# Hybrid decoder layer on eight cores: order of the query projections, place of the sample's index scores, and place of one tile's heads and search

### Which function is being tuned?

```python
def index_scores(qi, wi, ki, q_pos, k_pos):
    dots = einsum("bthd,bld->bthl", qi, ki)                 # 16 index heads x 64
    s = einsum("bth,bthl->btl", wi, relu(dots))
    return where(k_pos <= q_pos, s, -inf)

def attn(q, k, v, qi, ki, wi):                              # 8 query heads x 128, 2 KV heads
    sc = index_scores(qi, wi, ki, ...)
    _, idx = top_k(sc, 256)                                 # 256 keys of each query
    return softmax(q . k[idx] * HEAD_DIM ** -0.5) @ v[idx]

def mixer_layer(x, pos, conv_buf, ...):
    p = split_proj(rmsnorm(x, norm_in) @ w_in)
    q = partial_rope(rmsnorm(p["q"], g_q), pos, 32); k = partial_rope(rmsnorm(p["k"], g_k), pos, 32)
    qi = partial_rope(p["q_idx"], pos, 16)                  # no norm
    ki = partial_rope(rmsnorm(p["k_idx"], g_kidx), pos, 16)
    attn = attn_fn(q, k, p["v"], qi, ki, p["w_idx"] / 32)
    conv = short_conv(p["c"] * p["h"], conv_buf, w_conv)    # depthwise, width 3
    mix = concat([attn * silu(p["z_attn"]), p["b"] * conv * silu(p["z_conv"])])
    return x + mix @ w_out, k, v, ki, new_buf
```

### What does the change do?

The two halves of the index queries are projected first and the attention queries after them. The sample's index scores (17 pieces and one for the weights) stand beside query jobs 15 to 34 instead of in the F part; they use banks 6 and 7, and the sample's index queries are laid out token by head instead of head by token. In the F part the sample's search, keys and values come at earlier groups and, for search and keys, closer together. All 24 heads items of p = 3 (1536 keys, three chunks) stand in the F part, as well as six instead of four items beyond the fixed ones; the search of p = 1, 2 and 3 is spread over units by a budget, with what doesn't fit left for the attention stage. There the slots of p are mixed with the heads of p + 4, each of the tiles p = 3 to 7 has scores and mask buffers of its own, and two waits on them are gone. An unused constant of 512 columns is no longer loaded.

```diff
+    T64 = sb([128, 8, 4], BF16)
-    Q64 = R6.sb([128, 2, 8, 2, 4], BF16)
+    Q64 = R6.sb([128, 2, 4, 8, 2], BF16)
-    ISA, ISB, ISC = [R2.sb([128, n], F32) for n in (1536, 2048, 1792)]
-    NBA, NBB, NBC = [R2.sb([128, n], BF16) for n in (1536, 2048, 1792)]
+    IS4, IS5, IS6, IS7 = [R2.sb([128, n], F32) for n in (2048, 1792, 1280, 768)]
+    NB3, NB4, NB5, NB6, NB7 = [R2.sb([128, n], BF16) for n in (1536, 2048, 1792, 1280, 768)]
...
-    qjobs = [(c, i) for c in range(4) for i in range(9)]
+    QC = (2, 3, 0, 1)
+    qjobs = [(c, i) for c in QC for i in (8, 0, 1, 2, 3, 4, 5, 6, 7)]
+    NI = 18
...
-    ITEMS += head_items(1) + head_items(2)
+    ITEMS += head_items(1) + head_items(2) + head_items(3)
     n_tail_items = len(ITEMS)
     for p in range(8):
-        hs = head_items(p + 3) if p + 3 < 8 else []
+        hs = head_items(p + 4) if p + 4 < 8 else []
...
-    n_ahead = 4
+    n_ahead = 6
     n_tail_items += n_ahead
...
-    at_index = spread_over(INDEX_PIECES, [3.7 + 1.0 * n_ for n_ in range(18)] + [21.7 + 1.34 * n_ for n_ in range(19)])
-    at_keys = spread_over(KEY_PIECES, [12.2, 16.5, 20.5, 24.2] + [26.5 + 2.2 * n_ for n_ in range(13)])
-    at_values = spread_over(VALUE_PIECES, [54.5 + 2.0 * n_ for n_ in range(19)])
+    n_in_q = 17
+    in_q = [("scores", j) for j in range(n_in_q)]
+    at_index = spread_over([pc for pc in INDEX_PIECES if pc not in in_q and pc[0] != "weights"],
+                           [2.0] + [3.0 + 0.95 * n_ for n_ in range(4)] + [7.0 + 1.05 * n_ for n_ in range(KS)])
+    at_keys = spread_over(KEY_PIECES, [3.4 + 1.7 * n_ for n_ in range(17)])
+    at_values = spread_over(VALUE_PIECES, [32.0 + 2.0 * n_ for n_ in range(19)])
+    at_job = [[] for _ in range(NQ)]
+    at_job[15].append(("weights", 0))
+    for j_ in range(n_in_q):
+        at_job[15 + (6 * j_) // 5].append(("scores", j_))
...
     for i_ in range(n_tail_items):
-        pos_ = i_ * (4 * (len(groups) - 2 - n_tail)) // n_tail_items
+        if i_ < n_tail_items - n_ahead:
+            pos_ = i_ * (4 * (len(groups) - 10 - n_tail)) // (n_tail_items - n_ahead)
+        else:
+            pos_ = 4 * (len(groups) - 10 - n_tail) + 32 * (i_ - n_tail_items + n_ahead) // n_ahead
         tail_at[n_tail + pos_ // 4][pos_ % 4].append(i_)
...
-    search_pieces = [("open", 1, 0)] + [("step", 1, k_) for k_ in range(KBIS)] + [("mask", 1, 0)]
-    first_u = groups[chunk0_group][0] + 1
-    for n_, piece_ in enumerate(search_pieces):
-        search_at[min(len(units) - 2, first_u + n_ * (len(units) - 1 - first_u) // len(search_pieces))].append(piece_)
-    search_at[len(units) - 1] = [("open", 2, 0)]
+    search_pieces = []
+    for p_ in range(1, 4):
+        last_ = max(i_ for i_, it_ in enumerate(ITEMS) if it_[0] == "heads" and it_[1] < 16 * chunk_base[p_ + 1])
+        ready_ = next(g_ for g_ in range(len(groups)) if last_ + 3 in sum(tail_at[g_], []))
+        cost_ = 256 * (TORD[p_] + 1) * 0.00104 + 0.75
+        search_pieces.append((groups[ready_][0] + 1, "open", p_, 0, 3.0))
+        search_pieces += [(0, "step", p_, k_, cost_) for k_ in range(KBIS)]
+        if p_ < 3:
+            search_pieces.append((0, "mask", p_, 0, 1.0))
+    credit = 0.0
+    for u_ in range(len(units)):
+        credit = min(credit, 0.0) + (2.2 if units[u_][0] == "hc" and units[u_][2] == 2 else 4.6)
+        while search_pieces and search_pieces[0][0] <= u_ and credit > 0.0:
+            search_at[u_].append(search_pieces[0][1:4])
+            credit -= search_pieces.pop(0)[4]
+    left_over = [pc_[1:4] for pc_ in search_pieces]
...
+            load_q(2)
+            g.wait_ge(s_xs, 17)
+            load_f(0)
+            load_f(1)
+            load_q(3)
...
@@ q_mm @@
+                for what, j in at_job[m]:
+                    sample_mm(what, j)
...
@@ sample_mm @@
                         for jj in range(4):
                             c0 = ((j % 4) * 4 + jj) * 128
-                            ins = pe.transpose(out=psb[TB[t % 2]][:, jj * 128:(jj + 1) * 128], in_=PG[j // 4][:, c0:c0 + 128],
+                            ins = pe.transpose(out=psb[6][:, jj * 128:(jj + 1) * 128], in_=PG[j // 4][:, c0:c0 + 128],
                                                identity=ident_b)
...
-                            ins = pe.matmul(ps[2][:, jj * 64:(jj + 1) * 64], lhsT=kiTg[(j - 1) % 2][:, jj // 2, :], rhs=q64[:, jj % 2, :],
+                            ins = pe.matmul(ps[7][:, jj * 64:(jj + 1) * 64], lhsT=kiTg[(j - 1) % 2][:, jj // 2, :], rhs=q64[:, jj % 2, :],
                                             start=True, stop=True)
...
@@ the search in the attention stage, VectorE @@
-            for p in range(2, 8):
-                if p > 2:
-                    bisect_open(p)
+            for what, p, k in left_over:
+                search(what, p, k)
+            bisect_mask(3)
+            for p in range(4, 8):
+                bisect_open(p)
                 for k in range(KBIS):
                     bisect_step(p, k)
                 bisect_mask(p)
...
@@ chunk_act, ScalarE @@
-                if p >= 6:
-                    ac.wait_ge(s_nb, p - 3)
```

More of the change, by code:

```diff
@@ L148, in build_program @@
     MIX_s = sb([128, 16, 32], BF16)
+    ones_f = sb([128, 128], F32)
+    Dw = sb([128, 64], F32)
+    T64 = sb([128, 8, 4], BF16)
     Us = sb([128, 8], F32)
@@ L198, in build_program @@
     o_r3 = o_ring + 8192 * NF
-    jq = [alloc_at(o_r3 + 1024 * j, [128, 512], BF16) for j in range(4)]
+    jq = [alloc_at(o_r3 + 2048 + 1024 * j, [128, 512], BF16) for j in range(4)]
     R6 = Region(o_tq)
@@ L263, in build_program @@
     IS2 = R2.sb([128, 1024], F32)
+    IS3 = R2.sb([128, 1536], F32)
     assert R2.o <= o_tq
@@ L437, in spread_over @@
         return out
-    at_index = spread_over(INDEX_PIECES, [3.7 + 1.0 * n_ for n_ in range(18)] + [21.7 + 1.34 * n_ for n_ in range(19)])
-    at_keys = spread_over(KEY_PIECES, [12.2, 16.5, 20.5, 24.2] + [26.5 + 2.2 * n_ for n_ in range(13)])
-    at_values = spread_over(VALUE_PIECES, [54.5 + 2.0 * n_ for n_ in range(19)])
+    n_in_q = 17
[8 more added lines that the diff above has]
+        at_job[15 + (6 * j_) // 5].append(("scores", j_))
     pieces_at = [at_index.get(g_, []) + at_keys.get(g_, []) + at_values.get(g_, []) for g_ in range(len(groups))]
     TBN = {}
-    for pcs_ in pieces_at:
+    for pcs_ in at_job + pieces_at:
         for what_, j_ in pcs_:
@@ L472, in build_program @@
         if n_ < 4:
-            g_ = group_of(("scores", 4 * n_ + 3))
+            continue
         elif n_ < 20:
@@ L478, in build_program, with group_after @@
         pool_loads.append((g_, 1, n_))
+    def group_after(i_):
+        return next(g_ for g_ in range(len(groups)) if i_ in sum(tail_at[g_], []))
+    pool_loads.append((n_tail, 2, 0))
+    for p_ in (3, 4):
+        last_ = max(i_ for i_, it_ in enumerate(ITEMS) if it_[0] == "heads" and it_[1] < 16 * chunk_base[p_ - 1])
+        pool_loads.append((group_after(last_ + 2) + 1, 3, p_))
     pool_loads.sort()
@@ L569, in _ @@
                     sp.dma_start(out=WR[32 * h:32 * h + 32, q, :], in_=W2[32 * q:32 * q + 32, h, :]).then_inc(d_wr, 16)
[L570 to L573, removed]
+            sp.wait_ge(s_qte, 10)
+            sp.dma_start(out=T64[0:64], in_=QIT_s[64:128, :, 0:4]).then_inc(d_q64, 16)
+            sp.dma_start(out=T64[64:128], in_=QIT_s[0:64, :, 0:4]).then_inc(d_q64, 16)
             sp.wait_ge(s_Fo, 8)
@@ L716, in _ @@
             g.memset(Zp, 0.0).then_inc(s_sp, 1)
-            for m in range(18):
-                js = (m + 1) % NJ
[L720 to L726, removed]
+            g.memset(ones_f, 1.0).then_inc(s_sp, 1)
+            load_q(2)
[3 more added lines that the diff above has]
+            load_q(3)
+            for r in range(18):
+                m = NI + r
+                js = (m + 1) % NJ
+                g.wait_ge(s_qst, r + 1)
+                g.wait_ge(s_qtr, m - NJ + 1)
                 g.tensor_copy(out=kb[js].rearrange("p (h d) -> p h d", h=4)[:, :, 32:128],
                               in_=tq[js].rearrange("p (h d) -> p h d", h=4)[:, :, 32:128]).then_inc(s_qc, 1)
-            load_q(3)
-            g.wait_ge(s_qr, NQ)
[L732 to L742, removed]
+                if r == 2:
+                    load_f(2)
+                for n in range(4):
+                    if r == 15 + (6 * (4 * n + 3)) // 5 - NI + 1:
+                        gather_page(n)
+            g.wait_ge(s_qr, NQ)
             def diag(p):
@@ L751, in diag @@
                                 op=ALU.mult).then_inc(s_dg, 1)
+            for _, what, n in pool_loads:
+                if what == 0:
+                    load_f(n)
+                elif what == 1:
+                    gather_page(n)
+                elif what == 2:
+                    g.wait_ge(s_n4, 2)
+                    g.wait_ge(d_cm, 16)
+                    g.tensor_copy(out=cmaskb, in_=cmask).then_inc(s_ap, 1)
+                else:
+                    diag(n)
             def gate(p):
```

(98 more changed lines are left out.)

58 lines of the change are left out of this document (19 added, 39 removed).

### What does the profiler show before the change?

The page is one execution under the profiler, slowest core; times in us unless marked ns, Lnnn a source line. Parts: engine busy times, 40 slices in busy tenths (PEclk is TensorE's granted clock), DMA queues, the critical chain, the costliest instruction groups (busy, mean ns, idle before and its releaser), DMA issues.

```text
span 986.5 us, 19276 instructions; the slowest of 8 cores (978.0 to 986.5 us)
## 1 busy us (share of the span) xinstructions
PE 901.9 (91%) x6878; PEld 516.2 (52%) x6878; DVE 538.0 (55%) x1377; ACT 501.8 (51%) x922; POOL 159.6 (16%) x273
## 2 busy tenths in 40 slices
PE   4589899999999998989999999777888899799999
PEld 2356554444567666766766655322334456444444
DVE  3378856642225454733554246899999998012212
ACT  2487845532333656656000265699899887600000
POOL 2036552100001111111221000020101102300000
PEclk9899999999999998999999999999999999989999
DMA  9968339940025856656899220400000005665554
GB/s 203 290 229 182 139 64 159 179 87 1 1 48 105 150 107 114 106 104 129 141 161 164 50 44 2 86 1 1 1 1 1 1 1 95 151 150 144 142 149 114
DMA packets 28732, 98.54 MB, mean 100 GB/s; under 512 B 7257, under 2 KB 9313, under 8 KB 22881
## 3 DMA queue, kind: packets, MB, share of 16 engines
q0 software_dynamic: 9792, 59.05, 34.2%
q1 hardware_dynamic: 18850, 38.28, 12.9%
HBM read 145.49 MB, written 10.81 MB: 158 GB/s over the span
## 4 chain that ended last, share of the span: by engine, by line
PE 72%; ACT 14%; DMA 5%; issue 4%; DVE 2%; POOL 1%; ACTq 0%; POOLq 0%; SPq 0%; DVEq 0%
PE psum L979 27%; PE psum L847 12%; PE psum L1148 11%; ACT t L1711 5%; DMA t<-w_kv 3%; PE psum L895 3%; PE psum L824 3%; PE psum L909 3%; ACT t L1713 2%; PE psum L911 2%; DMA t<-xall 2%; PE psum L945 2%; PE psum L1048 1%; PE psum L876 1%; ACT t L1580 1%
## 5 line engine op out<-in xcount | busy, mean ns | idle before, releaser
L979 PE MATMUL psum<-t,t 128*128 128x384 bf16 (+1 forms) x1920 | 300.9, 313 | 0.5 <-ACT t L1752 0.5
L979 PEld LDWEIGHTS psum<-t,t 128*128 128x128 bf16 x1920 | 184.1, 99 | 95.0 <-issue 6.1
L1416 DVE TENSOR_SCALAR_CACHE_REDUCE t<-t,t 128x512 bf16<-128x512 f32 (+6 forms) x98 | 151.5, 1546 | 3.3
L1711 ACT ACTIVATE t<-psum 128x1024 bf16<-128x1024 f32 x140 | 137.3, 1033 | 21.6 <-PE psum L895 21.6
L847 PE MATMUL psum<-t,t 128*128 128x512 bf16 x576 | 130.0, 379 | 0.0
L1148 PE MATMUL psum<-t,t 128*128 128x512 bf16 x512 | 113.4, 384 | 0.0
L895 PE MATMUL psum<-t,t 128*128 128x512 bf16 (+1 forms) x304 | 83.3, 363 | 24.2 <-ACT t L1711 14.9
L1567 DVE TENSOR_TENSOR t<-psum,t 128x512 f32<-128x512 f32 (+1 forms) x36 | 22.8, 634 | 124.5 <-PE psum L1148 120.9
L847 PEld LDWEIGHTS psum<-t,t 128*128 128x128 bf16 x576 | 54.9, 98 | 59.7
L824 PE MATMUL psum<-t,t 128*128 128x512 bf16 x272 | 75.7, 398 | 8.0 <-DMA t<-w_kv 8.0
L1148 PEld LDWEIGHTS psum<-t,t 128*128 128x128 bf16 x512 | 50.5, 99 | 61.2 <-issue 2.9
(11 more groups left out here) (209 smaller groups left out, 1158.5 us busy)
## 6 DMA issues: line engine op xcount, KB each, us to landing
t<-w_f POOLq DMA_DIRECT2D x20, 1024.0 KB, 10.6
t<-xall SPq DMA_DIRECT2D x17, 1024.0 KB, 16.6
t<-w_q POOLq DMA_DIRECT2D x4, 2048.0 KB, 19.2
t<-w_out POOLq DMA_DIRECT2D x4, 2048.0 KB, 15.8
t<-xall SPq DMA_DIRECT2D x32, 256.0 KB, 4.5
y_own<-t SPq DMA_DIRECT2D x32, 256.0 KB, 3.3
t<-w_kv POOLq DMA_DIRECT2D x4, 592.0 KB, 22.5
v_own<-t SPq DMA_DIRECT2D x8, 128.0 KB, 3.9
```

Of the source, the lines that this page charges most:

```text
L979: ins = pe.matmul(ps[bk][:, 0:nn], lhsT=Wf[l % NF][:, kt, sub * 128:(sub + 1) * 128], rhs=xnT_own[:, kt, c0:c0 + nn], start=kt == 0, stop= ...
L1416: chain(v.tensor_scalar(out=jb[:, 0:nk], in0=IS[p][:, 0:nk], scalar1=bis[:, 6:7], scalar2=None, op0=ALU.is_ge, op1=ALU.add, accum_out=bis[ ...
L1711: ac.activation(out=Rh[ORD[i] % 4], in_=PP[i % 2], func=AF.Relu)._wait_ge(s_qk, ORD[i] + 1).then_inc(s_rl, 1)
```

### What were the times without the change?

| | us |
|---|---|
| time, median of 3 (lowest, highest) | 989.85 (987.88, 989.88) |
| the profiled execution, its own time | 988.56 |
| span of its slowest core, on which the profile is | 986.5 |
| TensorE busy | 901.9 (91%) |
| VectorE busy | 538.0 (55%) |
| ScalarE busy | 501.8 (51%) |
| GpSimd busy | 159.6 (16%) |

### What was expected?

TensorE was taken to bound the queries and F part, with attention waiting on ScalarE's relu and exp. Attention -25, items in the F part +24, idle time -8, search +3 give -6 us: 984 us, between 974 and 993.

### Faster or slower?

Change in run time: -0.9%.

The changed kernel takes 980.05 us (median; 978.30 to 981.52) against 988.89 us of the kernel before on the same chip: a ratio of 0.991, 95% interval 0.9887 to 0.9933, so it is 8.8 us faster. Some executions of either kernel run at a lower clock on one die and take longer; all comparisons here leave those out.

A forecast was written before the change was run, and what follows sets the result against it.

The forecast's parts named there:

- The attention stage loses 25 us: Attention stage: 26 items leave, each costing ScalarE 1.03 us; up to 27 us lost, counted as 25.
- the nearly full VectorE did not set that stage before: Attention stage: no TensorE wait for VectorE's search is listed, although VectorE was 94 to 96% busy up to 830 us.
- it was ScalarE's relu alone: Attention stage: what TensorE waited for was ScalarE's relu and exp, about 31 us in all.
- 26 items cost the F part 24 us: F part: the moved items' matmuls join a stage without idle TensorE time at its end, adding 24 us.
- The price of 0.94 us for an item: F part: 16 matmuls, 2.6 us alone, recurred every 4.54 us with about two items, so about 0.94 us each.
- The sample's scores only change place: Query stage: scores move there from the F part, both bounded by TensorE (132.6 of 134 us busy); no net cost.
- The F part gets 8 of its 10 idle us back, and the search costs it 3: F part: sample's search falls where VectorE has no gating work, regaining 8 us; third tile's search steps cost 3 us.
- the gain of the sample's move: F part: 8 us of idle time regained by moving the sample's work, less 3 us for search; 5 us net.
- The way to the other side: F part: denser keys, page loads and search steps stall TensorE 12 us, only 4 regained; 997 us; slower had chance 0.19.

### Why was the prediction right, and where its sum was wrong?

Forecast were 984 us (974 to 993) and faster as the likeliest; measured were 980.05 us, 8.8 us less, where the sum gave 6. The direction and the place of the gain were right. That the number came close is partly luck, since one term was 7.6 us too high and others too favourable. Stages are compared below by their mean over the eight cores.

**The main cause.** 26 groups of index heads (two TensorE matmuls, a relu of 1.03 us on ScalarE, and the sum over heads) moved from the attention stage, where TensorE waits for ScalarE, into the F part, where ScalarE was less than half busy. With these groups put back and all else as changed, the F part took 342.2 us instead of 358.6 and attention 238.2 instead of 215.3: they cost 16.4 us in one place, 0.7 in the query stage, and save 22.9 us in the other, 5.8 us of the gain. The rest of the change, above all the sample's relocation, gives 2.9 us by the sum of the stages; its total alone (ratio 0.9989, interval 0.9975 to 1.0003) isn't clear of no change. But the groups' move does not pay by itself. Made without the sample's relocation it left the kernel 0.87% slower than before: the sample's pieces then end so late that the groups, and with them the searches that need them, come too late for the F part, and VectorE has 198.5 us of work in the attention stage instead of 166.1.

**"The attention stage loses 25 us": right in direction, a little large.** It lost 22.6 us. ScalarE's busy time there fell from 206.4 to 181.2 us and TensorE's from 195.7 to 177.6. The reading that the nearly full VectorE did not set that stage before was right: with half of the search's steps left out of the kernel before, VectorE had 89 us less to do and the stage was 237.5 us instead of 237.9. The chain that ended last went through ScalarE (41%) and TensorE (44%) there, by its named lines on the slowest core. That it was ScalarE's relu alone is not shown, since the groups took work from both engines and no run takes it from one. The Trainium skill ("Perfetto Trace Analysis", Identifying the Most-Contended Engine) advises to optimize the engine with the highest occupancy first, and calls occupancy a fair measure, for Vector and Scalar, of how close an engine is to its roofline. This trace agrees only in part: over the whole stage ScalarE has most (206.4 us, VectorE 199.1), but up to 830 us VectorE had more than ScalarE (193.4 against 182.4 of 204 us), and nothing was gained by relieving it.

**What the prediction left out: the search had to move too.** It priced what the search would cost in the F part, but not what it would cost where it was. With the groups moved but the search of the tiles of 1024 and 1536 keys left in the attention stage, that stage took 230.8 us instead of 215.3, and the whole kernel was 0.64% slower than before. VectorE's 199 us fit under 238 us of stage, but not under 215, since the last tiles' slots need masks that come out of a serial chain. So the second limit lay 7 us under the first (237.9 against 230.8), and only the move of both passes it.

**"26 items cost the F part 24 us": the largest miss, 16.4 measured.** The price of 0.94 us for an item came from a period of 4.54 us in the chain of waits near the F part's end, taken as one group of 16 matmuls with two items; by these numbers it should even have been (4.54 - 2.6) / 2 = 0.97 us. The timeline of TensorE in the same stretch of the kernel before (start, duration, L979 the F part's groups, L895 heads, L876 sums over heads) shows otherwise:

```profile
568.15 2.11 PE L979 MATMUL psum<-t,t 128*128 128x384 bf16 x12
570.10 0.59 PE L895 MATMUL psum<-t,t 128*128 128x512 bf16 x2
570.63 0.40 PE L876 MATMUL psum<-t,t 128*32 128x512 bf16 x4
570.96 1.47 PE L979 MATMUL psum<-t,t 128*128 128x384 bf16 x8
572.27 0.59 PE L895 MATMUL psum<-t,t 128*128 128x512 bf16 x2
572.70 2.11 PE L979 MATMUL psum<-t,t 128*128 128x384 bf16 x12
```

The period holds 12 + 8 = 20 of the F part's matmuls, a group and a quarter, which at 2.6 us for 16 are 3.25 us. Two items with one set of sums are the other 1.3 us, or 0.65 us an item; the run with the items back gives 16.4 / 26 = 0.63 us. The row of the chain listed twelve matmuls, and the rest of the period was filled in by guess.

The sums are cheap because each fills 32 of 128 columns of the array. A full-width pair takes 0.43 us from its start to the next matmul when a group follows (572.27 to 572.70) and 0.53 us when the sums follow (570.10 to 570.63), and the four sums take another 0.33 us (570.63 to 570.96). So the sums add 0.43 us, as much as two full-width matmuls of the same length and not four. The Trainium skill ("TensorE: Matmul & The Clock Gate", Part 3: Packing small matmuls) says that matmuls on distinct column groups of the array run at the same time, and this trace agrees: one after the other at 0.215 us each they would need 0.86 us.

**"The sample's scores only change place": wrong by the waits that came with them.** The query stage grew by 14.1 us. The scores' work costs 8.2 us there (140.3 us for the stage with them and almost no waits, 132.1 without them). A further 7.5 us came from an order: the scores' step on VectorE stood behind a norm that waits for ScalarE's squares, so TensorE stood still in front of the next piece. Turning the order of these two on VectorE, and nothing else, brought the stage from 147.8 to 140.3 us and the kernel to 971 us. Without the scores the changed stage is 1.6 us shorter than before, and a wait of 1.4 us for GpSimd that it had before is gone. What left the F part pays for the work but not for the waits: with the items back, TensorE's busy time there was 337.3 us instead of 348.4. About 3 of these 11 us are not work but clock, by an estimate from the granted clock of the stage, 0.99 before and 1.00 after. That both stages kept TensorE nearly always busy was true before the change and said nothing of the dependencies that the pieces bring along.

**"The F part gets 8 of its 10 idle us back, and the search costs it 3": 5.9 and 0.** TensorE's idle time there fell from 10.4 to 4.5 us. Only 17 search steps beyond those of before were placed there, three of them on 1536 keys; with them the F part took 358.6 us and without them 358.8.

**How the errors add up.** The items were over-priced by 7.6 us, the attention stage's saving over-estimated by 2.1 (22.9 us for the items alone), and the gain of the sample's move by 2.1 (5 us forecast net of the search, 2.9 measured). With 0.7 us more in the query stage, -6 becomes -8.7 us.

**The way to the other side** (12 us of stalls from denser page loads and from the search) did not come: the DMA share of the F part is 0.54 on the slowest core after and was 0.56 before, and TensorE's stalls there more than halved.

### What carries over to other kernels?

Before a piece of work is moved between two stages, price it in both by what the engine that sets each stage gives up, and look at the second limit of the stage it leaves: a nearly full engine that nobody waited for became the wall here as soon as the first limit fell, and its work had to move along. To price an item inside an interleaved stream, count all instructions between two repeats in the timeline. When small pieces are put beside a saturated stream, try their step on each helper engine ahead of the step that waits longest; here that order alone was worth 7.5 us.

### What did the runs show of the hardware that was not expected?

TensorE's granted clock fell behind two long waits in the run with the search left late. There TensorE stood still for 6.4 and 6.6 us in front of two slots matmuls, waiting for masks (L1472). Behind the first wait the timeline of that run reads (start, duration, idle time before):

```profile
823.20 0.58 PE L942 MATMUL psum<-t,t 128*128 128x512 bf16 x1 [6.38 <-DVE t L1472]
823.58 0.63 PE L944 MATMUL psum<-t,t 128*128 128x512 bf16 x1
824.01 0.63 PE L942 MATMUL psum<-t,t 128*128 128x512 bf16 x1
...
829.16 0.39 PE L942 MATMUL psum<-t,t 128*128 128x512 bf16 x1
829.38 0.38 PE L944 MATMUL psum<-t,t 128*128 128x512 bf16 x1
829.60 0.39 PE L974 MATMUL psum<-t,t 128*128 128x260 bf16 x2
```

The matmuls of 512 columns start 0.43 us apart up to 829.16 us and 0.22 us apart from there: the granted clock was 0.50 from 823.2 to 829.2 us, the level of 1.2 GHz, and 1.00, the level of 2.4 GHz, up to the next wait. Behind the second wait it was 0.57 (847.5 to 854 us). From 638 to 818 us, ahead of most of this, TensorE stood still for 29.6 of 180 us in pieces of at most 1.4 us, and the clock was 0.99 on average.

The amount of idle time alone does not order the clocks. In the attention stage they were 0.980 before (42.2 us idle), 0.974 after (37.7 us) and 0.955 with the search left late (49.4 us). The last two have the same matmuls and busy times of 177.6 and 181.4 us. So, by estimate, about 4 of the 15.5 us that the late search cost came as slower matmuls behind its waits, and not as the waits themselves.
